# Whose DMA queue asks for the raw gate and up weights of the last chunk: GpSimd's in place of SyncE's

### Which function is being tuned?

```python
D_MODEL, SEQ, D_FF = 1024, 2048, 2816
def trunk_layer(x, p, ...):
    hn = rmsnorm(x, w_pre_mix)
    z = hn @ w_in
    ...                          # gated linear attention and sliding-window attention
    h = x + rmsnorm(mix, w_post_mix)
    f = rmsnorm(h, w_pre_ffn)
    f = (jax.nn.silu(f @ w_gate) * (f @ w_up)) @ w_down
    h = h + rmsnorm(f, w_post_ffn)
    h = h + jax.nn.sigmoid(h @ w_ple_gate) * (p @ w_ple_proj)
```

### What was edited?

`load_quarter` moves, word for word, from SyncE's program to GpSimd's: its waits and its DMA requests now stand in GpSimd's instruction stream at the same parts of the schedule. Buffers, sizes, semaphores and all other loads stay.

```diff
         @block.sync
-            def load_quarter(j, where):
-                if j == 0 and where == RAW_ORDER[0]:
-                    t = NT + NS - 1
-                    sp.wait_ge(t_pv.sem, t_pv.at(t, 1))
-                    sp.wait_ge(v_um.sem, v_um.at(t, 2 * DB))
-                    sp.wait_ge(v_put.sem, v_put.at(t, 2 * LD))
-                    sp.wait_ge(s_out, 16 * NS)
-                    sp.wait_ge(last_out, 16)
...
-                elif what == "qload":
-                    load_quarter(*a)
         @block.gpsimd
+            def load_quarter(j, where):
+                if j == 0 and where == RAW_ORDER[0]:
+                    t = NT + NS - 1
+                    gp.wait_ge(t_pv.sem, t_pv.at(t, 1))
+                    gp.wait_ge(v_um.sem, v_um.at(t, 2 * DB))
+                    gp.wait_ge(v_put.sem, v_put.at(t, 2 * LD))
+                    gp.wait_ge(s_out, 16 * NS)
+                    gp.wait_ge(last_out, 16)
+                if j == 1:
+                    if where == "11":
+                        gp.wait_ge(v_nm, (NORMS.index("F3") + 1) * KM)
+                    elif where == "22":
+                        gp.wait_ge(gd, phase_done("ple", 2))
+                    elif where == "21":
+                        gp.wait_ge(y_out, 16 * KM * 3)
+                    else:
+                        gp.wait_ge(tok_lo, len(TOK_ORDER))
+                if j >= 2:
+                    gp.wait_ge(m_lo, made_no(j - 2, SUM_PRODUCT[where]))
+                    if where == "11":
+                        gp.wait_ge(v_sum, 4 * (j - 1))
+                w = W_FF + FFN.index(("g", 2 * j + (where[0] == "2")))
+                n = (where[1] == "2") * KM * P // 2
+                gp.dma_start(q_raw[j % 2][where][:, :, :], A["w"][w:w + 2, :, n:n + KM * P // 2]
+                             .rearrange("u p k -> p u k")).then_inc(q_in[j % 2][where], 16)
...
                     for s in BESIDE[p]:
                         if s[0] == "tile":
                             tile(*s[1:])
+                        elif s[0] == "qload":
+                            load_quarter(*s[1:])
```

### Where does the old version spend its time?

The page is one execution under the profiler, slowest core; times in us unless marked ns, Lnnn a source line. Parts: engine busy times, 40 slices in busy tenths (PEclk is TensorE's granted clock), DMA queues, the critical chain, the costliest instruction groups (busy, mean ns, idle before and its releaser), DMA issues.

```text
span 2726.7 us, 38663 instructions
## 1 busy us (share of the span) xinstructions
PE 2654.3 (97%) x15096; PEld 2216.1 (81%) x15096; DVE 1363.4 (50%) x2246; ACT 943.3 (35%) x1777; POOL 197.7 (7%) x384
## 2 busy tenths in 40 slices
PE   6999999999999999999999999999999999999998
PEld 4777777877787779987777787777788889999998
DVE  5455552655565673034333557444224667454444
ACT  4345532443434443122222343433122444332222
POOL 0032000111000000011110001111000000000000
PEclk9999999999999999999999999999999999999999
DMA  7865587877777695655544577544445675545454
GB/s 255 314 228 184 199 290 249 270 250 248 242 252 252 231 364 188 226 181 179 172 158 167 193 262 251 172 157 157 158 152 192 234 266 203 179 167 186 163 189 144
DMA packets 226118, 580.89 MB, mean 213 GB/s; under 512 B 25856, under 2 KB 64640, under 8 KB 225536
## 3 DMA queue, kind: packets, MB, share of 16 engines
q1 hardware_dynamic: 225296, 576.31, 61.1%
q0 software_dynamic: 640, 2.10, 0.2%
HBM read 431.85 MB, written 147.65 MB: 213 GB/s over the span
## 4 chain that ended last, share of the span: by engine, by line
PE 86%; DVE 7%; ACT 3%; issue 2%; DMA 2%; SPq 1%; POOL 0%; DVEq 0%; ACTq 0%; POOLq 0%
PE ps L2419 49%; PE ps L2284 20%; PE ps L2366 7%; PE ps L2504 2%; PE ps L2524 1%; PE ps L2586 1%; PE ps L2624 1%; PE ps L2608 1%; PE ps L2613 1%; DMA wh<-whd 1%; DMA wld<-wl 1%; PE ps L2452 1%; DVE wl L1775 0%; ACT wh L1321 0%; DVE ssq L1928 0%
## 5 line engine op out<-in xcount | busy, mean ns | idle before, releaser
L2419 PE MATMUL ps<-bh,wh 128*128 128x512 f32 (+1 forms) x1008 | 366.6, 381 | 3.1 <-issue 1.4
L2419 PE MATMUL ps<-bh,wl 128*128 128x512 f32 (+1 forms) x1008 | 361.5, 375 | 0.0
L2419 PE MATMUL ps<-bl,wh 128*128 128x512 f32 (+1 forms) x1008 | 361.2, 375 | 0.0
L2419 PE MATMUL ps<-gh,wh 128*128 128x512 f32 (+1 forms) x848 | 283.9, 366 | 11.6 <-ACT res L1388 4.7
L2419 PE MATMUL ps<-gl,wh 128*128 128x512 f32 (+1 forms) x848 | 278.6, 359 | 0.0
L2419 PE MATMUL ps<-gh,wl 128*128 128x512 f32 (+1 forms) x848 | 278.3, 359 | 0.0
L2366 PE MATMUL ps<-tok,wh 128*128 128x288 f32 x1232 | 248.5, 297 | 7.2 <-DVE res L1852 5.4
L1802 DVE TENSOR_TENSOR mixF<-mixF,ps 128x512 f32<-128x512 f32 (+1 forms) x160 | 112.2, 703 | 219.6 <-PE ps L2419 219.4
L2419 PEld LDWEIGHTS ps<-bh,wh 128*128 128x128 f32 x1008 | 184.7, 189 | 43.6 <-issue 7.8
L2419 PEld LDWEIGHTS ps<-bh,wl 128*128 128x128 f32 x1008 | 184.7, 189 | 35.9
L2419 PEld LDWEIGHTS ps<-bl,wh 128*128 128x128 f32 x1008 | 185.0, 189 | 33.6
(11 more groups left out here) (246 smaller groups left out, 4468.5 us busy)
## 6 DMA issues: line engine op xcount, KB each, us to landing
wl<-wld SPq DMA_DIRECT2D x295, 512.0 KB, 4.5
wh<-whd SPq DMA_DIRECT2D x275, 512.0 KB, 3.6
w_raw<-in_w SPq DMA_DIRECT2D x102, 512.0 KB, 4.5
whd<-wh SPq DMA_DIRECT2D x102, 512.0 KB, 5.4
wld<-wl SPq DMA_DIRECT2D x102, 512.0 KB, 6.2
q_raw<-in_w SPq DMA_DIRECT2D x44, 512.0 KB, 6.2
zt<-zd SPq DMA_DIRECT2D x16, 1024.0 KB, 7.7
zd<-zst SPq DMA_DIRECT2D x56, 256.0 KB, 4.9
```

Source lines behind the costliest of these rows:

```text
L2419: last = MM(out, ww[SLOT[n]][:, w_], xx[:, kk, r_], start=(j == 0 and x == 0), stop=(j == len(ks) - 1 and x == 2))
```

### How long did it take before?

| what | before |
|---|---|
| time, median of 3 runs | 2727.66 us (2725.72 to 2730.99) |
| the profiled execution: its own time, its span | 2728.47 us, 2726.7 us |
| TensorE matmul busy | 2654.3 us (97%) |
| VectorE, ScalarE, GpSimd busy | 1363.4 us (50%), 943.3 us (35%), 197.7 us (7%) |
| chain that ended last | PE 86%, DVE 7%, ACT 3%, issue 2%, DMA 2%, SPq 1% |
| `q_raw` loads: SyncE's queue, 44 of 512 KB, first and last asked for | 2142.0 and 2576.5 us |
| their median time from issue to landing (least, most) | 6.2 us (4.1, 10.7) |
| loads of GpSimd's queue: 8 of 256 KB at the start, median to landing | 7.2 us |
| q0 software_dynamic (GpSimd's queue) in the whole span | 640 packets, 2.10 MB |

### Did it help?

The kernel needs nearly the same time, 0.49% more.

| | before | after |
|---|---|---|
| time, median | 2728.38 us (6 runs, 2725.72 to 2730.99) | 2741.73 us (6 runs, 2738.39 to 2747.01) |
| span of the profiled execution | 2726.7 us | 2736.6 us |

The ratio is 1.0049, with a 95% interval of 1.0038 to 1.0060: slower by about 13 us. The profiled execution of after is the fastest of its six, so its trace holds 9.9 us of the 13.

A forecast was written before the change was run, and what follows sets the result against it. The prediction took TensorE, busy for 97% of the span, to bound the kernel where the change acts. Minus 1.36 us and perhaps another 0.5 us of smaller waits gave 2726.0 us, between 2720 and 2732.

The forecast's parts named there:

- What the change adds: At GpSimd's requests for quarters: a slower landing, 7.2 us for 256 KB against 6.2 us for 512 KB, covered by products.
- products of about 7 us each: Between a quarter's request and its use: products said to last about 7 us each, covering the slower landing.
- the sum: Whole kernel: minus 1.36 us, perhaps another 0.5 us of smaller waits, giving 2726 us, no change beyond 0.2%.
- Earlier requests: GpSimd, idle by then, can ask for later quarters up to a pair earlier, as soon as their buffers are free.
- The gain: At 2155.57: TensorE's 1.36 us wait for a wl queued behind the first four quarters' 2 MB on SyncE would go.
- GpSimd's slower landing: Quarters asked for by GpSimd: 7.2 us for 256 KB at the start, against 6.2 us for 512 KB before.
- The other side: In 11 pairs: quarters share DMA engines with wh and wl loads, 1 us delay each, 2739 us; chance of slower 0.13.

### Why was the prediction wrong?

The main cause: on its own queue GpSimd asked for quarters as soon as their buffers were free, and there 1 to 2.5 MB of them shared the DMA engines with weight tiles that TensorE needed about 6 us later. The wl tile of product 4, the sixth of a pair's seven, landed 7.3 us after its request instead of 4.8; a tile beside five quarters took 9.1 us instead of 3.6. TensorE stood still for 1.4 to 2.8 us at a time, and the pairs took 374.9 us instead of 363.3. With the same queue and the requests held back to SyncE's old moments the kernel took 2729.96 us, against 2741.73 with the change and 2728.3 before, and the pairs took 364.5 us. With SyncE's own queue and early requests it took 2760.59 us, with stalls of 1.2 to 1.6 us before product 4 in three pairs; the rest is in part SyncE's own waits, which that order put ahead of the weights.

Point by point:

- **What the change adds.** The prediction asked whether a quarter had time to land, and found it covered by "products of about 7 us each". The quarters did have time, but this was the step that failed, twice. Five products take 15.98 us by the chain of waits, so one takes 3.2 us and not 7. And the deadline that mattered was that of the other loads, whose delay the sum put at nothing: the two tiles of product 4 have 6.4 us between the freeing of their slot and their use, the wl request stands 0.4 us behind the freeing, and wl landed 4.8 us after it, a margin of about 1.2 us. Two quarters of 512 KB beside them cost 2.5 us, and TensorE waited 1.41 us.
- **Earlier requests.** The prediction told of quarters "up to a pair earlier" as of a gain. They are the harm. SyncE's fixed order had put one quarter right behind product 4's weights and three behind the next pair's wl loads. With a wait that only kept the quarters off product 4's weights the kernel still took 2740.07 us: the quarters met the weights of the down block, and TensorE stalled 2.85 and 3.00 us there.
- **The gain.** The 1.36 us of idle TensorE behind the first four quarters did go, by the mechanism named: the wl request fell from 1.74 to 0.47 us and the chain shows no stall there. That wl landed 8.6 us after its request, before 12.3. From a wait of 0.42 us at about 2124 us, which all five traces have, to the first product of the pairs it is 121.8 to 122.0 us in the three traces in which GpSimd asks for these quarters, and 123.5 and 123.7 us in the two in which SyncE does: a gain of about 1.6 us. It does not show in the time with the requests held back, 2729.96 us. GpSimd asked for these quarters at about 2033 us instead of 2142, beside a load of 1 MB (og) that the chain of waits runs through, which landed in 10.1 us, before in 7.9. But with early requests on SyncE's queue, where nothing had changed up to there, it took 9.7 us, so what asking that early costs stays open.
- **GpSimd's slower landing.** Hardly seen: 6.0 us against 6.2, and 6.6 us when GpSimd asked at SyncE's old moments.
- **The other side.** The prediction named this mechanism, quarters that share the DMA engines with the weights' loads, as the strongest way to be slower, with 1 us in each of 11 pairs and 2739 us, and gave it a chance of 0.13. The time was 2741.73 us. That 2739 came so near is in part chance: not every pair lost 1 us, six waits put down to issue ahead of the products sum to 9.2 us, before two to 1.0. In the trace TensorE's idle times over 0.2 us in the pairs sum to 19.2 us, before to 10.1.
- **A term left out.** Of the 11.6 us that the pairs lost, 9.1 us are those idle times. Behind the longest, 2.84 us, the clock fell: five products took 17.72 us instead of 15.98, 1.7 us more. The other 0.8 us may be restarts, by an estimate: a pair's seven products take 22.36 us in one piece before, and 15.98 and 6.63 us around such a stall, 0.25 us more, and the trace has 17 waits over 0.2 us against 13.

The Trainium skill, "DMA: Bandwidth & Descriptors", under "Issuing engines are not separate DMA queues", says that DMAs started from different engines run on the same 16 DMA engines and interleave. The trace agrees, as far as it goes: between 2363 and 2370 us each queue moved 1.05 MB, together 300 GB/s, and wl came 2.5 us later than before; no row names the single engines.

### What carries over to other kernels?

An in-order queue is also a priority list: a prefetch that stands behind an urgent load there loses that place when another engine asks for it, and then "as early as its buffer allows" can be the worst moment. Before moving a load, look for the tightest load near it, not at its own slack: time from slot free to use, less time to ask and to land, here 6.4 less 0.4 and 4.8 us. If it must move, keep its moment with a wait on the progress of the engine that consumes, which here took the time from 2741.73 back to 2729.96 us, with 2728.3 before.

### What did the runs show of the hardware that was not expected?

- The two queues' packets differ in the same stretch, 2363 to 2370 us of after: 1.05 MB in 288 packets on GpSimd's queue, in 544 on SyncE's, so 3.6 KB each against 1.9. What that does to the share each gets was not isolated.
- Stalls of TensorE cost more than their length where the granted clock fell behind them. Of after, 2276 to 2281 us, right after the stall of 2.84 us, against five products at the full level; columns: stretch, sum, busy PE, PEld, DVE, ACT, POOL, granted clock, DMA share, GB/s:

```profile
2276.00:2281.00 5.00, 4.73 (x24) 4.76 (x25) 4.09 (x4) 0.12 (x1) 0.32 (x1) 0.66 0.15 57
2353.00:2369.00 16.00, 16.00 (x121) 15.79 (x119) 7.97 (x7) 7.57 (x9) 2.17 (x3) 1.00 0.44 149
```

A mean of 0.66 says that part of these 5 us ran at the lower of the two levels, 1.2 GHz (0.50) in place of 2.4. The cost is the 1.7 us that the five products behind the stall took longer. The stalls of 1.4 us brought no such fall in this trace: the granted clock of 2360 to 2400 us, with one of them inside, is 1.00. Length alone does not decide it: with early requests on SyncE's queue a stall of 2.85 us, over at 2324.09 us, brought none (1.00 from 2320 to 2335 us).
